# A two-layer attention and feed-forward trunk on eight cores: the attention units' roots on GpSimd, and five small moves

### What is the reference?

```python
def layer(x, l, cond, rope, ctx_k, ctx_v):
    sh1, sc1, g1, sh2, sc2, g2 = ada_modulation(cond, w_ada[l], b_ada[l])
    h = rms_norm(x, norm1_g[l]) * (1.0 + sc1) + sh1
    p_pool, p_q, p_k, p_v, p_uv = jnp.split(h @ w_in[l], SPLITS, axis=-1)
    ...
    y_b = diff_attention(q1, q2, k1, k2, v, lam)      # (softmax(q1 k1) - lam * softmax(q2 k2)) v
    y_b = (rms_norm(y_b, subln_g[l]) * (1.0 - lam_init)).reshape(B, L, ATTN_WIDTH)
    ...
    y = jnp.concatenate([y_a, y_b, y_c], axis=-1) @ w_out[l]
    x = x + g1 * y
    h2 = rms_norm(x, norm2_g[l]) * (1.0 + sc2) + sh2
    gate, up = jnp.split(h2 @ w_ffn_in[l], 2, axis=-1)
    return x + g2 * ((jax.nn.silu(gate) * up) @ w_ffn_out[l])
```

### Which lines change?

Six things change. The root of each attention unit is made by GpSimd, one unit at a time, as an addition and a power of minus one half; the square root of 128 that comes of the mean goes into the gain row, and ScalarE's two operations for it are gone. `scale` comes one step earlier. In the output product the last unit's scaling goes from after group 0 to after group 2, its turn from group 4 to group 7, and the first sum of squares (`stat`) from group 4 to group 5. The feed-forward and its second product start at other banks. The sums of squares of token tile 1 for the second layer's first norm go from the end of layer 0 into the first product of layer 1, and the bound sums left over after the third block of columns are no longer drained there. A logarithm on one column, `LNEPS`, stands in ScalarE's program after the first part of the last product.

```diff
         if pair and U["nkc"] == 10:
-            U.update(out=end, square=end + 4.5, scale=end + 10.5, turn=end + 11, y=end + 11.5)
+            U.update(out=end, square=end + 4.5, scale=end + 9.5, turn=end + 11, y=end + 11.5)
         elif pair:
-            U.update(out=end, square=end + 3.5, root=end + 7, scale=end + 8.6, turn=end + 11, y=end + 11.9)
+            U.update(out=end, square=end + 3.5, scale=end + 7.6, turn=end + 11, y=end + 11.9)
         else:
-            U.update(out=end, square=end + 2.1, root=end + 5, scale=end + 6.5, turn=end + 8, y=end + 8.5)
+            U.update(out=end, square=end + 2.1, scale=end + 5.5, turn=end + 8, y=end + 8.5)
...
-        def sgv_mm(l, t):
+        def sgv_mm(l, t, between=None):
...
-            for k, cc in by_k if spread else by_chunk:
+            for n, (k, cc) in enumerate(by_k if spread else by_chunk):
                 c = t * 4 + cc
+                if n == 16 and between is not None:
+                    between()
...
-                sgv_mm(l, t)
+                sgv_mm(l, t, (lambda: stat_ffn(1, 18)) if l == 1 and t == 0 else None)
...
-                        if len(sums) > 2:
+                        while len(sums) > 2:
                             bound_sums(*sums.pop(0))
...
-                if i == 1:
-                    while sums:
-                        bound_sums(*sums.pop(0))
...
                     if k == 4 and g >= 3:
-                        stat(("n2", l), *WO[g - 3])
+                        for due in {4: (), 5: (1, 2)}.get(g, (g - 3,)):
+                            stat(("n2", l), *WO[due])
...
-                if g == 4:
+                if g == 7:
                     turn(l, UNITS[11])
 
             late = [WO[23], WO[22], WO[21]]
+            state["fb"] = 0
...
             e.wait_ge(*psum.emptied(("upf", l, NFF - 2, NT - 1)))
+            state["fb"] = 4 if l == 0 else 3
...
-                stat_ffn(1, 18)
...
                 exp(l, g)
                 if g == 8:
                     bound_root(l, 1)
-                if g in LN_AT:
-                    head_ln(l, LN_AT[g])
-                if g - 1 in LN_AT:
-                    head_root(l, LN_AT[g - 1])
-            head_ln(l, UNITS[11:])
-            head_root(l, UNITS[11:])
...
                 gained(m, s)
+                if s == 0 and m == 6:
+                    e.activation(out=LNEPS[:], in_=EPSB[:], func=AF.Ln).then_inc(*act_rstd.up("lneps"))
...
-            e.tensor_scalar(out=GROW, in0=GROW, scalar1=1.0 - lam_init(l), scalar2=None, op0=ALU.mult).then_inc(*dve_grow.up(l))
+            e.tensor_scalar(out=GROW, in0=GROW, scalar1=(1.0 - lam_init(l)) * math.sqrt(128.0), scalar2=None, op0=ALU.mult).then_inc(*dve_grow.up(l))
...
-                if g == 0:
+                if g == 2:
                     unit_scale(l, UNITS[11])
-                if g == 4:
+                if g == 7:
                     unit_y(l, UNITS[11])
...
+        def head_root(l, U):
+
+            i = U["i"]
+            b = i % 2
+            e.wait_ge(*dve_o.at((l, i, "ss")))
+            e.tensor_scalar(out=RZ[:, b, 12:16], in0=RZ[:, b, 12:16], scalar1=128.0 * EPS, scalar2=None,
+                            op0=ALU.add).then_inc(*pool_ss.up((l, i)))
+            e.wait_ge(*pool_ss.at((l, i)))
+            e.tensor_tensor(out=RZ[:, b, 16:20], in0=RZ[:, b, 12:16], in1=NEGH[:].to_broadcast([128, 4]),
+                            op=ALU.pow).then_inc(*pool_rz.up((l, i)))
+
+        roots_due = [[(l, U["square"] + 1, U) for U in UNITS] for l in range(2)]
+
+        def head_roots(l, before):
+            while roots_due[l] and roots_due[l][0][1] < before:
+                head_root(l, roots_due[l].pop(0)[2])
...
                 if n == 0:
+                    head_roots(key[1], len(STEPS) + 9)
...
             i = slot_of[key]
+            if in_slot[i] is not None and in_slot[i][0] == "ada" and in_slot[i][2] >= 8:
+                head_roots(in_slot[i][1], {j: g for g, j in ADA_MM.items()}[in_slot[i][2] // 2 * 2])
+            if in_slot[i] is not None and in_slot[i][0] == "out":
+                head_roots(in_slot[i][1], len(STEPS) + 9)
```

More of the change, by code:

```diff
@@ L186, in build @@
     EPSB = sb("EPSB", [128, 1], F32)
+    NEGH = sb("NEGH", [128, 1], F32)
+    LNEPS = sb("LNEPS", [128, 1], F32)
     A_QT, A_KT, A_VT, A_UT = 0, 12288, 26624, 41184
@@ L258, in build @@
     act_nb = count("act_nb")
-    act_rz = count("act_rz")
+    pool_ss = count("pool_ss")
+    pool_rz = count("pool_rz")
     pe_sq = count("pe_sq")
@@ L432, in build @@
         if pair and U["nkc"] == 10:
-            U.update(out=end, square=end + 4.5, scale=end + 10.5, turn=end + 11, y=end + 11.5)
+            U.update(out=end, square=end + 4.5, scale=end + 9.5, turn=end + 11, y=end + 11.5)
         elif pair:
-            U.update(out=end, square=end + 3.5, root=end + 7, scale=end + 8.6, turn=end + 11, y=end + 11.9)
+            U.update(out=end, square=end + 3.5, scale=end + 7.6, turn=end + 11, y=end + 11.9)
         else:
-            U.update(out=end, square=end + 2.1, root=end + 5, scale=end + 6.5, turn=end + 8, y=end + 8.5)
+            U.update(out=end, square=end + 2.1, scale=end + 5.5, turn=end + 8, y=end + 8.5)
     TURN_AT = {U["turn"]: U for U in UNITS}
-    LN_AT = {UNITS[i + 1]["root"]: UNITS[i:i + 2] for i in range(0, 8, 2)} | {U["root"]: [U] for U in UNITS[8:11]}
-    ROOT_OF = lambda i: i | 1 if i < 8 else i
     T = lambda i: TMPF[:, i, :]
@@ L1042, in sgv_root @@
             e.activation(out=ST6[:, 36:40], in_=ST6[:, 32:36], func=AF.Exp, scale=-0.5).then_inc(*act_sgu.up((l, t)))
[L1044 to L1060, removed]
         def exp(l, g):
@@ L1445, in unit_out @@
                 e.wait_ge(*psum.full(("yb", l, i - 2)))
-                e.wait_ge(*act_rz.at((l, ROOT_OF(i - 2))))
+                e.wait_ge(*pool_rz.at((l, i - 2)))
             wide = PS[:, O_BANK:O_BANK + 2, 0:387].rearrange("p b (c n) -> p b c n", n=129)
@@ L1483, in unit_scale @@
             b = i % 2
-            e.wait_ge(*act_rz.at((l, ROOT_OF(i))))
+            e.wait_ge(*pool_rz.at((l, i)))
             e.wait_ge(*dve_grow.at(l))
@@ L1748, in pair_sum @@
             e.tensor_tensor(out=SQB[n % 4], in0=SQB[(n - 1) % 4], in1=SQB[n % 4], op=ALU.add).then_inc(*pool_sq.up((tag, t, m)))
+        def head_root(l, U):
[11 more added lines that the diff above has]
+                head_root(l, roots_due[l].pop(0)[2])
+        e.memset(NEGH[:], -0.5).then_inc(*pool_ss.up("negh"))
+        e.wait_ge(*pool_ss.at("negh"))
         in_slot = [None] * RING_SLOTS
```

### What did one profiled run look like?

How to read it: one execution, slowest core, us unless ns; L and a number is a source line. 1 busy time by engine, 2 the same in 40 slices (tenths; PEclk the granted TensorE clock), 3 DMA queues, 4 the chain that set the end, 5 groups by cost and what they waited for, 6 DMA issues and landing times.

```text
span 1282.8 us, 22387 instructions; the slowest of 8 cores (1278.3 to 1282.8 us)
## 1 busy us (share of the span) xinstructions
PE 1200.9 (94%) x7392; PEld 600.1 (47%) x7392; DVE 563.2 (44%) x1065; ACT 544.2 (42%) x792; POOL 158.2 (12%) x223
## 2 busy tenths in 40 slices
PE   2799999999999999999999999999999999999996
PEld 1344455644444444444445445565444444444445
DVE  1358868656311111213246786875631111112346
ACT  2484689957411111101147568995741111111114
POOL 2011520013010000000010152001300000000000
PEclk9999999999999999999999999999999999999998
DMA  9965355433174643123332424433315142323315
GB/s 179 196 146 83 56 77 87 78 56 52 21 122 70 99 66 66 34 46 58 59 60 52 90 50 78 91 67 67 51 23 92 33 66 37 62 46 51 57 29 197
DMA packets 34188, 94.75 MB, mean 74 GB/s; under 512 B 5536, under 2 KB 11296, under 8 KB 33312
## 3 DMA queue, kind: packets, MB, share of 16 engines
q0 software_dynamic: 24336, 75.41, 36.1%
q1 hardware_dynamic: 9744, 17.91, 4.2%
HBM read 158.22 MB, written 10.49 MB: 132 GB/s over the span
## 4 chain that ended last, share of the span: by engine, by line
PE 76%; ACT 7%; DVE 6%; DMA 5%; issue 5%; POOL 0%; DVEq 0%; ACTq 0%; POOLq 0%; SPq 0%
PE PS L842 29%; PE PS L869 10%; PE PS L825 6%; PE PS L666 5%; PE PS L554 5%; PE PS L802 5%; ACT ARENA L1074 4%; PE PS L879 4%; PE PS L650 3%; PE PS L570 2%; PE PS L914 2%; DMA RING<-w_ada 2%; DMA RING<-w_in 2%; PE PS L586 1%; DVE ARENA L1320 1%
## 5 line engine op out<-in xcount | busy, mean ns | idle before, releaser
L842 PE MATMUL PS<-HY,RING 128*128 128x512 bf16 x1728 | 374.6, 379 | 2.0 <-DVE ARENA L1525 2.0
L842 PEld LDWEIGHTS PS<-HY,RING 128*128 128x128 bf16 x1728 | 168.6, 98 | 205.3 <-issue 3.8
L1525 DVE TENSOR_TENSOR ARENA<-PS,XB 128x512 bf16<-128x512 f32 x132 | 84.5, 686 | 330.4 <-PE PS L842 272.4
L1089 ACT ACTIVATE XB<-PS 128x512 bf16<-128x512 f32 x132 | 70.7, 596 | 355.0 <-PE PS L842 316.9
L1074 ACT ACTIVATE ARENA<-PS,NBA 128x1024 bf16<-128x1024 f32 x176 | 185.0, 1115 | 11.5 <-PE PS L651 10.6
L952 ACT ACTIVATE SQ<-X 128x512 bf16<-128x512 f32 (+1 forms) x118 | 70.3, 613 | 195.3 <-DVE X L1518 157.8
L1518 DVE SCALAR_TENSOR_TENSOR X<-PS,MOD,X 128x512 f32<-128x512 f32 x90 | 66.9, 748 | 160.1 <-PE PS L879 128.5
L554 PE MATMUL PS<-HY,RING 128*128 128x512 bf16 x528 | 123.8, 383 | 5.3 <-DVE TMPF L1315 2.6
L869 PE MATMUL PS<-ARENA,RING 128*128 128x512 bf16 x576 | 126.3, 379 | 2.1 <-DVE ARENA L1525 1.4
L666 PE MATMUL PS<-ARENA 128*128 128x129 bf16 x1408 | 109.1, 222 | 2.5 <-DVE TMPF L1456 1.2
L666 PEld LDWEIGHTS PS<-ARENA 128*128 128x128 bf16 x1408 | 81.1, 98 | 37.8 <-issue 35.7
(11 more groups left out here) (169 smaller groups left out, 1233.0 us busy)
## 6 DMA issues: line engine op xcount, KB each, us to landing
RING<-w_ffn_in POOLq DMA_DIRECT2D x44, 512.0 KB, 5.8
RING<-w_ada POOLq DMA_DIRECT2D x36, 512.0 KB, 7.7
RING<-w_in POOLq DMA_DIRECT2D x17, 512.0 KB, 6.9
RING<-w_ffn_out POOLq DMA_DIRECT2D x16, 512.0 KB, 5.7
X<-xin SPq DMA_DIRECT2D x6, 1024.0 KB, 9.6
RING<-w_out POOLq DMA_DIRECT2D x8, 512.0 KB, 8.3
yout<-X SPq DMA_DIRECT2D x8, 512.0 KB, 3.6
ARENA<-w_ada POOLq DMA_DIRECT2D x6, 512.0 KB, 25.7
```

The lines of the kernel that those rows point to most:

```text
L842: ins = e.matmul(PS[:, base + t, :], slot[:, k, jj * 128:jj * 128 + 128], HY[:, k, tile(t)], start=(k == 0), stop=(k == 7))
L1089: e.activation(out=XB[:, b, :], in_=PS[:, psum.bank(key), :], func=AF.Silu).then_inc(*psum.empty(key))
L1525: e.tensor_tensor(out=ACTB[:, j, tile(t)], in0=PS[:, psum.bank(key), :], in1=XB[:, len(ffn_done) % 3, :], op=ALU.mult).then_inc(*psum.empt ...
```

### How fast was the old version?

| before | |
|---|---|
| median of 3 runs | 1285.74 us (1283.63 to 1486.55) |
| the profiled execution's own time | 1284.3 us |
| its span, slowest core | 1282.8 us (all cores 1278.3 to 1282.8) |
| TensorE busy | 1200.9 us, 94% |
| VectorE busy | 563.2 us, 44% |
| ScalarE busy | 544.2 us, 42% |
| GpSimd busy | 158.2 us, 12% |
| attention of layer 0 (167 to 275 us) | TensorE 99.55 us, ScalarE 95.38 us, VectorE 76.02 us, GpSimd 11.11 us of 108 us |
| attention of layer 1 (777 to 885 us) | TensorE 99.82 us, ScalarE 95.53 us, VectorE 76.06 us, GpSimd 11.45 us of 108 us |
| last 33 us (1250 to 1283 us) | TensorE 22.01 us, ScalarE 13.82 us, VectorE 20.21 us |

### What was predicted before the run?

TensorE, busy 94% of the span, was taken to bound the kernel; terms summed to 12.2 us, of which 11 us came off 1285.7 us, giving 1275 us, 8 times in 10 between 1268 and 1283 us.

### Did it help?

The kernel now needs 0.98% less time.

The changed kernel takes 1271.86 us (median of 4 runs, 1271.38 to 1272.73) against 1285.09 us before (median of 4). The median before is then 1284.44 us, the ratio 0.9902, with a 95% interval of 0.9882 to 0.9921, and the difference 12.6 us, against 10.7 us forecast.

The account below looks back on a forecast made before the run.

Parts of the forecast that it names:

- Roots off ScalarE: Attention, both layers: seven roots per layer at about 0.5 us leave ScalarE, 7 us in all; half counted, 3.5 us.
- TensorE's wait in the output product for GpSimd's first pair of squares: Output product: the first sum of squares waits twice for GpSimd's pair; removing this was to gain 2.4 us.
- The PSUM banks of the feed-forward and its second product: Feed-forward and second product: TensorE's waits for banks, 2.0 us and 1.4 us, were to go.
- Sums of tile 1 at the layer's end: Layer's end: TensorE's 1.1 us wait for tile 1's sum and some 0.5 us of issue were to go, 1.6 us.
- The table load ahead of the last norm: Ahead of the last norm: a table load holds up VectorE and by it TensorE; 1.3 us to gain.
- the 1 us taken off for waits that come back: Whole kernel: some removed waits return as others, so 11 us was taken off instead of the summed 12.2 us.
- nothing new lies on TensorE's path: Whole kernel: the change adds nothing to TensorE's path; GpSimd has 97 of 108 us free in attention.
- The way to a slower kernel that the forecast named: Attention: GpSimd's power late, VectorE stops at the scaling; 24 roots at 2 us, 1320 us; chance 0.03 for over 2% slower.

### Why was the prediction nearly right, and where it was not?

The forecast was 1275 us, and 1271.86 us were measured (ratio 0.9902). The cause of the gain is the one that was named: TensorE is busy 94% of the span and does the same matmuls before and after; most of the time came out of its waits, above all at handovers between stages (8.5 of 11.0 us after the first exponential are idle time of TensorE). Three parts of the change were put back one at a time. With the feed-forward's and second product's banks put back, the three waits returned (1.0, 1.0 and 1.4 us) and the stages grew by 4.0 us. With the last unit's scaling, turn and first sum of squares back at their old places in the output product, the output products grew by 6.2 us. With only the roots put back on ScalarE, attention grew by 2.0 us.

The other three parts, the sums of tile 1, the bound sums and the table load, were not taken alone. In each of these three kernels the second product of layer 0 kept its 114.4 us, the stretch from the first gate product to the first exponential of layer 1 its 54.8 us, and the last part 39.9 to 40.2 us, so the banks, the places and the roots are not what shortened these stages. That the remaining parts did is argued from this and from the waits that went.

Term by term (the forecast added up six), from the lengths of stages averaged over the cores (forecast, then measured):

- *Roots off ScalarE, half of 7 us counted: 3.5 us.* Attention got 1.4 us shorter in layer 0 and 0.3 us in layer 1, 1.8 us unrounded. The half was too much. On cores whose granted clock stayed at 1.00 in layer 0, TensorE's waits for exponentials only went from 5.6 to 4.7 us. ScalarE soon waits for TensorE's scores instead (on core 1 its waits for them in attention of layer 1 went from 5.3 to 7.6 us), and in layer 1 the tenth unit's root stood on GpSimd behind a wait for a modulation product and two weight transfers: VectorE waited 2.37 us for it and TensorE 1.24 us for VectorE. With this root put ahead, attention took 100.5 and 100.4 us, together 2.9 us less than before.
- *TensorE's wait in the output product for GpSimd's first pair of squares, 2.4 us.* 2.7 us. With the new places there the output product takes 43.6 us whichever engine makes the roots.
- *The PSUM banks of the feed-forward and its second product, 2.0 + 1.4 us.* 3.9 us between the kernels, 4.0 us when they alone were put back: right, and a little more than the waits in the list.
- *Sums of tile 1 at the layer's end, 1.6 us.* This step failed. The second product got 2.2 us shorter, and the input products of layer 1 got 1.9 us longer up to the first gate product (54.4 to 56.3 us): 0.3 us are left. The two sum matmuls themselves moved there, and two waits came for them: tile 2's sums use the bank that ScalarE must first read for tile 1's root (1.1 us), and the second gating product waits 1.0 us for ScalarE, which now does that root later.
- *Bound sums no longer drained at once after the third block of columns: nothing forecast.* TensorE's waits there for ScalarE's squares, 1.3 us in each layer, are gone, and 0.6 us in each for VectorE stand in their place. From the first gate product to the first exponential the kernel takes 54.8 instead of 55.5 us in layer 1 and 57.3 instead of 57.7 us in layer 0: 1.1 us in all.
- *The table load ahead of the last norm, 1.3 us.* The last part got 1.6 us shorter, and TensorE's waits for its sums there went from 2.5 to 1.1 us. The load had stood at 1253.13 on ScalarE, between the first sums and the root that VectorE waited for; now it is done at 1238.3, before the sums exist. The Trainium skill, page "ScalarE: Activation LUTs", section "What ACT_TABLE_LOAD costs", gives about 1283 ns for the load itself; the trace agrees, at 1283 ns.

So the total came out well partly because errors cancelled: 3.0 us too much in attention and the tile sums, and 2.2 us too little in the banks, the output product, the table load and the bound sums. The sum of 12.2 us stands against 11.8 us between the two profiled executions (mean of the cores' spans, 0.9 us of it in the start) and 12.6 us between the medians; the 1 us taken off for waits that come back was not needed in the total, though two such waits came. And the forecast took its 11 us off 1285.7 us, where the median before is 1284.44 us; the two account for 1.0 and 1.3 of the 3.1 us by which it came out too high.

The sentence that was wrong as it stood is "nothing new lies on TensorE's path". GpSimd's root is 0.32 us of addition and 1.05 us of power, about three times the 0.5 us of ScalarE's pair, and it waits its turn in GpSimd's program. Moved alone, with the scaling one step earlier and all else as before, it made the kernel slower: 1287.46 us against 1285.10 us, ratio 1.0018 (1.0008 to 1.0027). The output product paid for it, 46.9 us instead of 44.9 in each layer, because VectorE took the last unit's scaling ahead of three adds that TensorE's next sum hung on. The way to a slower kernel that the forecast named, roots late behind GpSimd's other work and VectorE stopped at the scaling, is thus real; it was priced as 24 times 2 us, where with the last unit's scaling and the first sum at their old places it is 4 us over two output products; a root that stands late in GpSimd's program costs another 1.2 us in attention of layer 1, which the changed kernel still pays. What kept the 4 us away is the later place of the last unit's scaling and of the first sum. The forecast counted that move as a separate gain of 2.4 us; it is worth 6.2 us once the roots are on GpSimd.

The Trainium skill, page "PSUM — Partial Sum Buffer", section "Engine vs sequencer instructions", says that the queues of ScalarE, VectorE and GpSimd are strict FIFO. The trace agrees: the sums of the tenth unit were ready at 852.02, and the root began at 854.75, after the two transfers that stood ahead of it in the program and took 1.06 us from 853.62.

### What carries over to other kernels?

Look at each wait of the bounding engine by its releaser, and ask what releases that: here the handovers between stages (which PSUM bank comes next, which small step stands first in VectorE's order, where a table is loaded) gave more than the 4.9 us of work taken off ScalarE. Work given to an idle engine is paid for in latency and in program order, so the consumers must be moved with it; test the pair together and the one alone, since their effects need not add. Where only the slowest core counts, a stage that takes one of two lengths by core costs more than its mean. And a reduction moved into the next stage has to be checked for the bank and the engine that stage needs at that moment.

### What did the runs show of the hardware?

- GpSimd's power of 128x4 values takes 1053 ns, the addition of the same shape 323 ns (24 each). Its addition of 128x512 bf16 values takes 1206 ns: the power of 4 columns costs nearly as much as that.
- A wait of TensorE of 2.1 us in the output product was followed on some cores by some 4 us at a granted clock of 0.64 and then 0.50 (1.2 GHz), and on others by none; the stage then took 47.5 or 45.8 us. In the kernel before, with a wait of 1.2 us at that place, all cores took 44.9 us or within 0.1 us of it.
- In attention too the length goes by core in two values some 0.7 us apart (100.3 and 101.0 us in layer 0 after). On core 1 of the kernel before the granted clock is 0.55 and 0.60 from 183 to 187 us, after a sparse stretch of TensorE (1.11 us busy in 2 us). Core 0 of the same execution has as sparse a stretch (1.07 us in the same 2 us) and stays at 1.00; core 1 after, with at least 1.35 us busy in each 2 us there, stays at 1.00 too. What decides it isn't shown.
- Before the `w_out` transfers of layer 1 GpSimd begins 1.7 us after the product that frees their slots, on core 1 of both kernels and on cores 0, 2 and 3 of the changed one; at the same spot in layer 0 it is 0.6 us. The cause stays open; with a root put ahead of it GpSimd ran that root at once.
- The time to the first exponential differs by up to 2 us between the kernels' profiles, where their programs hardly differ (165.0, 166.3 and 167.0 us on the mean for the changed kernel, the root put ahead and the banks put back). Differences of 1 to 2 us of a whole run are therefore read from the stages and not from the median alone. Whether chance or the program sets the start stays open.
